# A decoder layer on eight cores: TensorE products on real data inside two waits, and a new order of VectorE's work around the residual

## The chip, the cores and the metric

The kernel runs on the eight cores of one Trainium2 chip. Each core computes 128 of the 1,024 output rows; the cores share nothing but the inputs, and each reads all the weights. The metric is the device time of one execution in microseconds, that of the slowest core.

## The reference

One layer: a token mixer of two branches (native sparse attention and retention), merged by gates and projected; then a SwiGLU feed-forward net (FFN). Both are wrapped in RMSNorm before and after. What matters here is the seam between the two:

```python
mix = (m_a * (y_a @ w_branch_a[l]) + m_b * (y_r @ w_branch_b[l])) @ w_out[l]
x = x + _rmsnorm(mix, g_post_mix[l])
h = _rmsnorm(x, g_pre_ffn[l])
f = (jax.nn.silu(h @ w_ffn_gate[l]) * (h @ w_ffn_up[l])) @ w_ffn_down[l]
x = x + _rmsnorm(f, g_post_ffn[l])
```

The model width is 1,024 and the FFN's is 2,816.

## The kernel before, in words

Matrix products keep float32 accuracy by splitting each operand in a high and a low part: `matmul3` issues three products, high by high, low by high and high by low, each of 128 x 512. The weights come in blocks of 128 x 2048 (1 MB), numbered in the order of use, `B_FFN` being the first of the FFN. A block takes one DMA into a slot of a ring (seven slots in this stage), a copy on ScalarE for the high part (`split_act`, line 284) and a subtraction on VectorE for the low part (`split_dve`, line 327). TensorE (PE) uses a block in 12 products, and then its slot is free for the next transfer, which SyncE issues in the order of the blocks.

Every engine works through an order that is written out by hand (`stage4_pe`, `stage4_act`, `stage4_dve`), and waits on semaphores. The FFN's input is normalised late: `h2` (in the trace `x_mid_gained`) is the row after the residual times the gain, not yet scaled by its own root mean square; the scale `tot[:, 9:10]` is applied to the FFN's gate and up products. The work at the seam is:

- `h2` in two halves of 512 columns: VectorE lines 1723 to 1732. It needs the product of two gains, which GpSimd makes at line 1783 once its DMAs have landed.
- for each half PE transposes it (`turn_rows(4, ...)` and `turn_rows(5, ...)`, shown at line 1498), ScalarE copies the high part (`rows_act`, line 1518), VectorE subtracts for the low part (`rows_dve`, line 1523), and PE multiplies it (`rows_project_pe`).
- `x2` (`x_mid`), the residual itself: VectorE lines 1735 and 1739. ScalarE squares and sums it (line 1648), VectorE takes the mean (line 1743), ScalarE the root (line 1650), VectorE the reciprocal (line 1745).
- Each FFN step j takes two blocks for gate and up, then silu (ScalarE, line 1659), the product with the up part (VectorE, line 1753), a transpose (`ffn_turn_pe`), its high and low parts (lines 1682 and 1686), and one block of the down projection (`ffn_down_pe`). `GATE_UP[0]` is blocks B_FFN and B_FFN+2, `GATE_UP[1]` is B_FFN+1 and B_FFN+3, `GATE_UP[2]` is B_FFN+4 and B_FFN+5.

ScalarE's order at the seam, which the diff leaves as it is: high parts of B_FFN+3 and B_FFN+4, the high part of the rows of half 1, then

```python
act.wait_ge(x_mid, 2)
act.wait_ge(o_sq, 2)
nc.scalar.activation(junk4[:], x2[:], ACT.Square, accum_out=tot[:, 6:7]).then_inc(h_sq, 1)
act.wait_ge(h_ms, 1)
nc.scalar.activation(tot[:, 8:9], tot[:, 7:8], ACT.Sqrt).then_inc(h_rms, 1)
split_act(act, B_FFN + 5)
```

Of the kernel before, what the change touches and what calls it, by code (L numbers as in the profile page):

```python
# [49 lines left out]
B_WO, B_FFN = B_WA + 4, B_WA + 8  # L50
# [45 lines left out]
def layer(nc, xt_d, x_d, w_d, const_d, rope_d, pad_d, gain_d, out_d):  # L96
    with ExitStack() as ctx:
# [169 lines left out]
        def n_mult(b):  # L267
            return b - 4
# [55 lines left out]
        def split_dve(dve, b):  # L324
            wait_hi(dve, b)
            hi, lo = split_of(b)
            nc.vector.tensor_tensor(lo, raw_of(b), hi.bitcast(F32), ALU.subtract).then_inc(block_lo, 1)  # L327
# [42 lines left out]
        def state_pe(pe, c):  # L370

            pe.wait_ge(kp_lo, c + 1)
            pe.wait_ge(xs_lo, c + 1)
            for f in range(KC):
                i = KC * c + f
                if i >= 3:
                    pe.wait_ge(g_added, i - 2)
                at = slice(f * P, (f + 1) * P)
                matmul3(ps[:, 5 + i % 3, :], xsh[:, at], xsl[:, at], kph[:, c % 2, :], kpl[:, c % 2, :],
                        True, True).then_inc(g_done, 1)  # L380

        def first_chunks_pe(pe):

# [1136 lines left out]
        def rows_dve(dve, i):  # L1520
            hi, lo, bank = turned_of(i)
            dve.wait_ge(tr_hi, i + 1)
            nc.vector.tensor_tensor(lo, bank, hi.bitcast(F32), ALU.subtract).then_inc(tr_lo, 1)  # L1523

        def rows_project_pe(pe, which, b, bank, half, k0=0, k1=4):

            if which == "att":
                pe.wait_ge(att_y, HEADS // 4 * (half + 1))
                hi, lo = turned[1]
            else:  # L1530
                pe.wait_ge(tr_lo, TURNED[which][1] + half + 1)
                hi, lo = turned[TURNED[which][0]]

            project_pe(pe, ps[:, bank, :], hi, lo, b - half, HALF, 4, 4 * half + k0, 4 * half + k1)
# [9 lines left out]
        def gate_up_bank(j):  # L1544
            return 2 + j % 3
# [28 lines left out]
        def stage4_pe(pe):  # L1574
            def turn_rows(i, done, src):
                pe.wait_ge(done, i % 2 + 1)
                rows_pe(pe, i, src)

            pe.wait_ge(att_exp, 3 * HEADS)
            pv_pe(pe, PV_GROUPS - 1)
            rows_project_pe(pe, "att", B_WA, 4, 0)
            rows_project_pe(pe, "att", B_WA + 1, 5, 0)
            rows_project_pe(pe, "att", B_WA + 2, 4, 1)
            rows_project_pe(pe, "att", B_WA + 3, 5, 1, 0, 3)
            turn_rows(2, mixed, mix)
            rows_project_pe(pe, "att", B_WA + 3, 5, 1, 3, 4)
            mix_whole_pe(pe, B_WO, 6)
            turn_rows(3, mixed, mix)  # L1590
            mix_whole_pe(pe, B_WO + 1, 7)
            rows_project_pe(pe, "mix", B_WO + 2, 6, 1)
            rows_project_pe(pe, "mix", B_WO + 3, 7, 1)
            turn_rows(4, h_row, h2)
            rows_project_pe(pe, "h", B_FFN, gate_up_bank(0), 0)
            turn_rows(5, h_row, h2)
            rows_project_pe(pe, "h", B_FFN + 1, gate_up_bank(1), 0)
            rows_project_pe(pe, "h", B_FFN + 2, gate_up_bank(0), 1)
            rows_project_pe(pe, "h", B_FFN + 3, gate_up_bank(1), 1)
            for j in range(2, FCH):  # L1600
                if j >= 3:
                    pe.wait_ge(f_hid, j - 2)
                for half in range(2):
                    rows_project_pe(pe, "h", GATE_UP[j][half], gate_up_bank(j), half)
                ffn_turn_pe(pe, j - 2)
                if j >= 3:
                    ffn_down_pe(pe, j - 3)
            for j in (FCH - 2, FCH - 1):
                ffn_turn_pe(pe, j)
                ffn_down_pe(pe, j - 1)  # L1610
            ffn_down_pe(pe, FCH - 1)
# [88 lines left out]
        def stage4_dve(dve):  # L1700
            def splits(blocks):
                for b in blocks:
                    if b not in POOL_SPLITS:
                        split_dve(dve, b)

            def half(g):
                return slice(g * HALF, (g + 1) * HALF)

            splits(range(ATT_SPLITS.stop, B_WO))
            dve.wait_ge(m_sig, 1)  # L1710
            for g in range(2):
                dve.wait_ge(multiplied, n_mult(B_WA + 2 + g))
                nc.vector.tensor_tensor(ps[:, 4 + g, :], ps[:, 4 + g, :], mlog[:, half(g)], ALU.mult).then_inc(a_out, 1)
                dve.wait_ge(a_out, g + 1)
                dve.wait_ge(b_out, 1)
                nc.vector.tensor_tensor(mix[:, half(g)], ps[:, 4 + g, :], tb[:, half(g)], ALU.add).then_inc(mixed, 1)
            split_dve(dve, B_WO + 2)
            rows_dve(dve, 3)
            splits((B_WO + 3, B_FFN))

            half_mean_dve(dve, 0, o_sq, o_ms)
            dve.wait_ge(x_gained, 2)
            nc.vector.tensor_tensor(ps[:, 4, :], ps[:, 6, :], gain[:, 1, half(0)], ALU.mult).then_inc(o_gain, 1)
            rows_rstd_dve(dve, 0, o_rms, o_rs)
            dve.wait_ge(o_gain, 1)
            nc.vector.scalar_tensor_tensor(out=h2[:, half(0)], in0=ps[:, 4, :], scalar=tot[:, 5:6],
                                           in1=xg[:, half(0)], op0=ALU.mult, op1=ALU.add).then_inc(h_row, 1)
            nc.vector.scalar_tensor_tensor(out=ps[:, 5, :], in0=ps[:, 7, :], scalar=tot[:, 5:6],
                                           in1=gain[:, 1, half(1)], op0=ALU.mult, op1=ALU.mult).then_inc(o_nrm, 1)
            rows_dve(dve, 4)  # L1730
            dve.wait_ge(o_nrm, 1)
            nc.vector.tensor_tensor(h2[:, half(1)], ps[:, 5, :], xg[:, half(1)], ALU.add).then_inc(h_row, 1)
            splits((B_FFN + 1, B_FFN + 2))
            for g in range(2):
                nc.vector.scalar_tensor_tensor(out=x2[:, half(g)], in0=ps[:, 6 + g, :], scalar=tot[:, 5:6],
                                               in1=gain[:, 0, half(g)], op0=ALU.mult, op1=ALU.mult).then_inc(o_nrm, 1)
            for g in range(2):
                dve.wait_ge(o_nrm, g + 2)
                nc.vector.tensor_tensor(x2[:, half(g)], x2[:, half(g)], xown[:, half(g)], ALU.add).then_inc(x_mid, 1)
            rows_dve(dve, 5)  # L1740
            split_dve(dve, B_FFN + 3)
            dve.wait_ge(h_sq, 1)
            nc.vector.tensor_scalar(tot[:, 7:8], tot[:, 6:7], 1.0 / D, EPS, ALU.mult, ALU.add).then_inc(h_ms, 1)
            dve.wait_ge(h_rms, 1)
            nc.vector.reciprocal(tot[:, 9:10], tot[:, 8:9]).then_inc(h_rs, 1)
            splits(range(B_FFN + 4, B_FFN + 6))
            dve.wait_ge(h_rs, 1)
            for j in range(FCH):
                splits(ffn_splits(j))
                dve.wait_ge(f_silu, j + 1)  # L1750
                if j >= 2:
                    dve.wait_ge(f_t, j - 1)
                nc.vector.scalar_tensor_tensor(out=hd[:, j % 2, :], in0=ps[:, gate_up_bank(j), 256:512], scalar=tot[:, 9:10],
                                               in1=sg[:, j % 2, :], op0=ALU.mult, op1=ALU.mult).then_inc(f_hid, 1)
                if j >= 2:
                    hidden_lo_dve(dve, j - 2)
            for j in (FCH - 2, FCH - 1):
                split_dve(dve, NB - FCH + j)
                hidden_lo_dve(dve, j)
            for g in range(2):  # L1760
                dve.wait_ge(e_sq, g + 1)
                if g == 0:
                    half_mean_dve(dve, 10, e_sq, e_ms)
                    dve.wait_ge(end_loaded, 16)
                nc.vector.tensor_tensor(y[:, half(g)], ps[:, 6 + g, :], gain[:, 2, half(g)], ALU.mult).then_inc(e_gain, 1)
            rows_rstd_dve(dve, 10, e_rms, e_rs)
            for g in range(2):
                dve.wait_ge(e_gain, g + 1)
                nc.vector.scalar_tensor_tensor(out=y[:, half(g)], in0=y[:, half(g)], scalar=tot[:, 15:16],
                                               in1=x2[:, half(g)], op0=ALU.mult, op1=ALU.add).then_inc(e_y, 1)  # L1770
# [170 lines left out]
```

## Time and profile before

| | |
|---|---|
| median of 3 runs | 504.32 us (504.03 to 504.76) |
| profiled execution | 505.94 us |
| its span, slowest core (core 4) | 504.1 us (cores: 496.5 to 504.1) |
| PE busy | 465.6 us, 92% |
| PE weight load busy | 389.4 us, 77% |
| VectorE (DVE) busy | 351.5 us, 70% |
| ScalarE (ACT) busy | 310.7 us, 62% |
| GpSimd (POOL) busy | 241.2 us, 48% |
| DMA | 93.08 MB, mean 185 GB/s |

The profile is one execution; its span runs from the first to the last instruction of a core. A timeline row has start, duration, engine, source line and operation, the tile written and the tiles read, and in brackets how long the engine was idle before it and what released it. PEclk is the granted clock of TensorE as a part of full speed. PE rows give the modelled duration of a product; products overlap, so the distance between two starts is the cost of one.

### The profile page before, as it was taken

The page shows a single profiled execution, that of the slowest core. Times are in us where ns is not written, and L with a number is a line of the kernel's source. Part 1 is how long each engine was busy: PE and PEld are TensorE (multiplying, and loading weights), DVE is VectorE, ACT ScalarE, POOL GpSimd, SP SyncE. Part 2 cuts the span into 40 slices and gives each one's busy share as a digit, 9 for nine tenths or more (in the row PEclk, how much of TensorE's full clock was granted, in tenths as well). Part 3 has the DMA queues.
Part 4 walks back from the last instruction along what each step waited for, and adds up shares of the span by engine and source line. Part 5 has one row for each costly group of instructions (what it writes and reads, how often), then busy time and mean ns, then how long its engine had stood idle before and what let it go on. Part 6 is the DMA issues. An engine that isn't in the chain of part 4 may idle for free.

```text
span 504.1 us, 6784 instructions; the slowest of 8 cores (496.5 to 504.1 us)
## 1 busy us (share of the span) xinstructions
PE 465.6 (92%) x2461; PEld 389.4 (77%) x2461; DVE 351.5 (70%) x522; ACT 310.7 (62%) x496; POOL 241.2 (48%) x223
## 2 busy tenths in 40 slices
PE   0988999999999989999979999999989699999995
PEld 0766888888887869998858888888775477888774
DVE  1658657456346978875775777677667799888784
ACT  2556343343225475777979788787775758666682
POOL 1249747446344318949496888585971300000000
PEclk9999999999999989999987999999999799999999
DMA  7966220220125599924221422444569999999971
GB/s 166 299 243 239 84 85 1 85 83 1 42 80 187 171 294 286 298 105 166 85 92 77 145 106 94 158 168 168 183 234 310 368 297 317 333 343 341 345 267 42
DMA packets 15617, 93.08 MB, mean 185 GB/s; under 512 B 2016, under 2 KB 2144, under 8 KB 6240
## 3 DMA queue, kind: packets, MB, share of 16 engines
q1 hardware_dynamic: 14400, 88.67, 52.1%
q0 software_dynamic: 1184, 3.98, 3.2%
q8 instruction: 20, 0.33, 0.3%
q14 instruction: 13, 0.11, 0.1%
HBM read 90.25 MB, written 0.52 MB: 180 GB/s over the span
## 4 chain that ended last, share of the span: by engine, by line
PE 55%; DVE 13%; DMA 12%; ACT 10%; issue 4%; POOL 3%; SPq 2%; DVEq 0%; ACTq 0%; POOLq 0%
PE ps L331 15%; PE ps L333 14%; PE ps L332 14%; DMA rope_tables<-rope 4%; DMA w_raw_ring<-weights 4%; DVE w_lo_ring L327 4%; DMA gain_rows<-gains 3%; PE ps L1248 2%; PE ps L1230 2%; ACT w_hi_ring L284 2%; DVE probs_T_lo_even L1308 2%; ACT w_hi_ring L290 2%; PE ps L1209 1%; PE ps L755 1%; DVE neg_max L1406 1%
## 5 line engine op out<-in xcount | busy, mean ns | idle before, releaser
L327 DVE TENSOR_TENSOR w_lo_ring<-w_raw_ring,w_hi_ring 128x2048 fp32r<-128x2048 f32 (+1 forms) x34 | 80.8, 2390 | 16.3 <-ACT w_hi_ring L284 16.2
L284 ACT ACTIVATE w_hi_ring<-w_raw_ring 128x2048 fp32r<-128x2048 f32 (+1 forms) x37 | 68.9, 1874 | 22.1 <-DMA w_raw_ring<-weights 22.1
L314 POOL TENSOR_TENSOR w_lo_ring<-w_raw_ring,w_hi_ring 128x1024 fp32r<-128x1024 f32 x30 | 71.3, 2390 | 0.9 <-ACT w_hi_ring L290 0.5
L331 PE MATMUL ps<-w_hi_ring,x_T_hi_odd 128*128 128x512 f32 (+2 forms) x172 | 65.6, 381 | 2.6 <-DVE w_lo_ring L327 2.6
L332 PE MATMUL ps<-w_hi_ring,x_T_lo_odd 128*128 128x512 f32 (+2 forms) x172 | 64.4, 375 | 0.0
L333 PE MATMUL ps<-w_lo_ring,x_T_hi_odd 128*128 128x512 f32 (+2 forms) x172 | 64.3, 374 | 0.0
L545 DVE SCALAR_TENSOR_TENSOR ret_state_pre<-ps,const_table,ret_state_pre 128x512 f32<-128x512 f32 x48 | 33.1, 751 | 30.2 <-PE ps L333 30.2
L331 PE MATMUL ps<-w_hi_ring,x_T_hi_even 128*128 128x512 f32 x64 | 25.6, 401 | 15.2 <-DVE w_lo_ring L561 13.3
L331 PEld LDWEIGHTS ps<-w_hi_ring,x_T_hi_odd 128*128 128x128 f32 x172 | 33.5, 195 | 8.0 <-DVE w_lo_ring L327 3.4
L1308 DVE TENSOR_TENSOR probs_T_lo_even<-ps,probs_T_hi_even 128x512 fp32r<-128x512 f32 x32 | 22.0, 686 | 24.0 <-ACT probs_T_hi_even L1302 24.0
L1431 POOL TENSOR_TENSOR probs_win_cmp<-probs_win_cmp,row_weight 128x640 f32<-128x640 f32 (+1 forms) x32 | 24.1, 776 | 29.7 <-DVE row_weight L1422 29.6
L331 PE MATMUL ps<-w_hi_ring,rows_T_hi 128*128 128x512 f32 x88 | 36.4, 414 | 1.8 <-DVE rows_T_lo L1523 1.4
L333 PEld LDWEIGHTS ps<-w_lo_ring,x_T_hi_odd 128*128 128x128 f32 x172 | 33.4, 194 | 5.8
L332 PEld LDWEIGHTS ps<-w_hi_ring,x_T_lo_odd 128*128 128x128 f32 x172 | 33.3, 194 | 4.6
L332 PE MATMUL ps<-w_hi_ring,rows_T_lo 128*128 128x512 f32 x88 | 35.1, 399 | 0.0
L333 PE MATMUL ps<-w_lo_ring,rows_T_hi 128*128 128x512 f32 x88 | 35.0, 398 | 0.0
L290 ACT ACTIVATE w_hi_ring<-w_raw_ring 128x1024 fp32r<-128x1024 f32 x30 | 31.7, 1060 | 1.9 <-DMA w_raw_ring<-weights 1.9
L1308 DVE TENSOR_TENSOR probs_T_lo_odd<-ps,probs_T_hi_odd 128x512 fp32r<-128x512 f32 (+1 forms) x32 | 17.6, 554 | 13.8 <-ACT probs_T_hi_odd L1302 13.7
L331 PEld LDWEIGHTS ps<-w_hi_ring,x_T_hi_even 128*128 128x128 f32 x64 | 12.3, 193 | 18.1 <-issue 13.3
L333 PE MATMUL ps<-w_lo_ring,x_T_hi_even 128*128 128x512 f32 x64 | 25.4, 397 | 0.0
L332 PE MATMUL ps<-w_hi_ring,x_T_lo_even 128*128 128x512 f32 x64 | 25.4, 397 | 0.0
L327 DVE TENSOR_TENSOR w_lo_last<-w_raw_last,w_hi_last 128x2048 fp32r<-128x2048 f32 x10 | 22.8, 2287 | 1.5 <-ACT w_hi_last L284 1.5
(333 smaller groups left out, 1346.8 us busy)
## 6 DMA issues: line engine op xcount, KB each, us to landing
w_raw_ring<-weights SPq DMA_DIRECT2D x51, 1024.0 KB, 7.4
w_raw_last<-weights SPq DMA_DIRECT2D x11, 1024.0 KB, 10.8
w_raw_late<-weights SPq DMA_DIRECT2D x6, 1024.0 KB, 10.6
x_rows<-x SPq DMA_DIRECT2D x8, 512.0 KB, 3.7
x_T_raw<-x_T SPq DMA_DIRECT2D x6, 512.0 KB, 4.6
w_raw_ring<-weights SPq DMA_DIRECT2D x4, 512.0 KB, 10.4
w_raw_more<-weights SPq DMA_DIRECT2D x2, 1024.0 KB, 9.4
gain_rows<-gains POOLq DMA_DIRECT2D x3, 512.0 KB, 9.1
```

What stands on the lines that cost most here:

```text
L284: nc.scalar.activation(split_of(b)[0], raw_of(b), ACT.Copy).then_inc(block_hi, 1)
L290: done = nc.scalar.activation(split_of(b)[0][:, at], raw_of(b)[:, at], ACT.Copy)
L314: done = nc.gpsimd.tensor_tensor(lo[:, at], raw_of(b)[:, at], hi[:, at].bitcast(F32), ALU.subtract)
L327: nc.vector.tensor_tensor(lo, raw_of(b), hi.bitcast(F32), ALU.subtract).then_inc(block_lo, 1)
L331: nc.tensor.matmul(out, xh_, wh_, start=first, stop=False)
L332: nc.tensor.matmul(out, xl_, wh_, start=False, stop=False)
L333: return nc.tensor.matmul(out, xh_, wl_, start=False, stop=last)
L545: nc.vector.scalar_tensor_tensor(out=G[:, f, :], in0=ps[:, 5 + i % 3, :], scalar=g, in1=G[:, f, :], op0=ALU.mult, op1=ALU.add).then_inc(g_ ...
L1230: mm = nc.tensor.transpose(ps[0:w, T_BANK + s % 2, j * P:(j + 1) * P], (Ps if kind == "sel" else Pw)[:, p % 3, kb * P:kb * P + w], ident)
L1248: mm = nc.tensor.matmul(ps[:, O_BANK, at].rearrange("p (a n) -> p a n", a=2), v, part[u % 2][0:w, :, j * P:(j + 1) * P], start=g in (0, 2) ...
L1308: nc.vector.tensor_tensor(ptl[u % 2][:, s % 2, 0:w], ps[:, T_BANK + s % 2, 0:w], pth[u % 2][:, s % 2, 0:w].bitcast(F32), ALU.subtract).the ...
L1431: done = nc.gpsimd.tensor_tensor(x, x, w, ALU.mult)
```

## The change

PE gets a helper that issues n products of rows that are in memory already (`turned[0]`, the transposed mix rows) into the bank that block B_FFN will write, with nothing reading the result. Eight stand ahead of the transposes of half 0, four behind them. VectorE makes the low rows of half 1 and the low parts of blocks B_FFN+3 and B_FFN+4 ahead of the residual's four instructions, where they stood behind them. The order of ScalarE, GpSimd and SyncE is as before.

```diff
+        def keep_busy_pe(bank, x, n):
+
+            for _ in range(n):
+                nc.tensor.matmul(ps[:, bank, :], x[:, 0, :], x[:, 0:4, :], start=True, stop=True)
...
             rows_project_pe(pe, "mix", B_WO + 3, 7, 1)
+            keep_busy_pe(gate_up_bank(0), turned[0][0], 8)
             turn_rows(4, h_row, h2)
+            keep_busy_pe(gate_up_bank(0), turned[0][0], 4)
             rows_project_pe(pe, "h", B_FFN, gate_up_bank(0), 0)
...
             splits((B_FFN + 1, B_FFN + 2))
+            rows_dve(dve, 5)
+            splits((B_FFN + 3, B_FFN + 4))
             for g in range(2):
                 nc.vector.scalar_tensor_tensor(out=x2[:, half(g)], in0=ps[:, 6 + g, :], scalar=tot[:, 5:6],
                                                in1=gain[:, 0, half(g)], op0=ALU.mult, op1=ALU.mult).then_inc(o_nrm, 1)
             for g in range(2):
                 dve.wait_ge(o_nrm, g + 2)
                 nc.vector.tensor_tensor(x2[:, half(g)], x2[:, half(g)], xown[:, half(g)], ALU.add).then_inc(x_mid, 1)
-            rows_dve(dve, 5)
-            split_dve(dve, B_FFN + 3)
             dve.wait_ge(h_sq, 1)
             nc.vector.tensor_scalar(tot[:, 7:8], tot[:, 6:7], 1.0 / D, EPS, ALU.mult, ALU.add).then_inc(h_ms, 1)
             dve.wait_ge(h_rms, 1)
             nc.vector.reciprocal(tot[:, 9:10], tot[:, 8:9]).then_inc(h_rs, 1)
-            splits(range(B_FFN + 4, B_FFN + 6))
+            split_dve(dve, B_FFN + 5)
```

## Rows read from the trace of the kernel before

**Rows 1.** Spans of the cores, with the mean granted clock of TensorE.

```profile
core 4: 504.1 us, clock 0.979
```

**Rows 2.** Chain that ended last, core 4, ahead of the seam (start, us, what).

```profile
391.62 4.30 POOL gain_rows L1783
```

**Rows 3.** Timeline of PE, core 4, from the transposes to the first down product.

```profile
397.56 1.11 PE L1498 MATMUL ps<-const_table,x_mid_gained 128*128 128x128 f32 x4 [2.85 <-DVE x_mid_gained L1726]
400.09 0.79 PE L331 MATMUL ps<-w_hi_ring,rows_T_hi 128*128 128x512 f32 x1 [1.41 <-DVE rows_T_lo L1523]
...
404.05 0.39 PE L331 MATMUL ps<-w_hi_ring,rows_T_hi 128*128 128x512 f32 x1
...
404.74 0.60 PE L1498 MATMUL ps<-const_table,x_mid_gained 128*128 128x128 f32 x4
...
413.78 0.39 PE L331 MATMUL ps<-w_hi_last,rows_T_hi 128*128 128x512 f32 x1
...
416.50 0.39 PE L331 MATMUL ps<-w_hi_last,rows_T_hi 128*128 128x512 f32 x1
...
425.77 0.50 PE L331 MATMUL ps<-w_hi_ring,ffn_hidden_T_hi 128*128 128x512 f32 x1 [0.44 <-DVE ffn_hidden_T_lo L1686]
```

**Rows 4.** Windows of core 4 (busy us of each engine, clock, DMA share, GB/s).

```profile
402.00:404.00 2.00, 2.00 (x6) 1.61 (x5) 2.00 (x2) 0.91 (x1) 0.00 (x0) 0.51 1.00 397
404.00:406.00 2.00, 2.00 (x12) 1.64 (x12) 2.00 (x3) 0.60 (x1) 0.00 (x0) 1.00 0.75 309
```

**Rows 5.** Timeline of VectorE, core 4.

```profile
399.35 0.69 DVE L1523 TENSOR_TENSOR rows_T_lo<-ps,rows_T_hi 128x512 fp32r<-128x512 f32 x1 [1.17 <-ACT rows_T_hi L1518]
...
400.55 4.49 DVE L327 TENSOR_TENSOR w_lo_ring<-w_raw_ring,w_hi_ring 128x2048 fp32r<-128x2048 f32 x2
404.95 1.41 DVE L1735 SCALAR_TENSOR_TENSOR x_mid<-ps,row_stats,gain_rows 128x512 f32<-128x512 f32 x2
406.27 1.28 DVE L1739 TENSOR_TENSOR x_mid<-x_mid,x_own 128x512 f32<-128x512 f32 x2
407.47 0.69 DVE L1523 TENSOR_TENSOR rows_T_lo<-ps,rows_T_hi 128x512 fp32r<-128x512 f32 x1
...
410.69 0.16 DVE L1745 RECIPROCAL row_stats<-row_stats 128x1 f32<-128x1 f32 x1 [0.27 <-ACT row_stats L1650]
...
417.91 2.29 DVE L327 TENSOR_TENSOR w_lo_ring<-w_raw_ring,w_hi_ring 128x2048 fp32r<-128x2048 f32 x1
```

**Rows 6.** Timeline of ScalarE, core 4.

```profile
407.59 1.06 ACT L1648 ACTIVATE out_rows<-x_mid 128x1024 f32<-128x1024 f32 x1 [1.61 <-DVE x_mid L1739]
408.56 0.18 ACT L1648 ACTIVATION_READ_ACCUMULATOR out_rows<-x_mid 128x1 f32 x1
410.45 0.20 ACT L1650 ACTIVATE row_stats<-row_stats 128x1 f32<-128x1 f32 x1 [1.71 <-DVE row_stats L1743]
410.56 1.91 ACT L284 ACTIVATE w_hi_last<-w_raw_last 128x2048 fp32r<-128x2048 f32 x1
...
415.96 1.91 ACT L284 ACTIVATE w_hi_ring<-w_raw_ring 128x2048 fp32r<-128x2048 f32 x1
```

**Rows 7.** Core 4's last part: PE's timeline, the chain, a window.

```profile
483.26 0.47 PE L331 MATMUL ps<-w_hi_ring,rows_T_hi 128*128 128x512 f32 x1 [0.29 <-DVE w_lo_ring L327]
...
486.94 0.50 PE L331 MATMUL ps<-w_hi_ring,ffn_hidden_T_hi 128*128 128x512 f32 x1 [0.46 <-DVE ffn_hidden_T_lo L1686]
...
468.05 13.85 DMA w_raw_ring<-weights
...
480.00:485.00 5.00, 4.71 (x21) 3.58 (x21) 3.42 (x2) 3.87 (x5) 0.00 (x0) 1.00 1.00 375
```

**Rows 8.** PE partly idle: a window of core 4; PE's timeline and a window, core 0.

```profile
364.00:368.00 4.00, 2.98 (x24) 2.59 (x23) 1.75 (x3) 3.16 (x7) 4.00 (x3) 1.00 1.00 365
...
392.03 0.66 PE L1498 MATMUL ps<-const_table,x_mid_gained 128*128 128x128 f32 x4 [2.15 <-DVE x_mid_gained L1726]
...
394.00:396.00 2.00, 1.91 (x5) 1.52 (x6) 2.00 (x3) 2.00 (x2) 0.00 (x0) 0.55 1.01 315
```

## The prediction

> **What bounds the kernel now.** I read the spans of the cores first: the time is that of the slowest core, and core 4 with 504.1 us is the one profiled [rows 1]. The profiled execution took 505.94 us, so 1.8 us lie around its span; the median of the runs shown is 504.32 us, 1.6 us below that execution. I make the sum as a shift of core 4 and put it on the median.
>
> Next the chain of work that ended last. Ahead of the change it runs through a late DMA of gains and GpSimd's product of them [rows 2]; neither is touched. The reader is then to see in PE's timeline [rows 3] that PE waits 2.85 us for the first half of the scaled rows, transposes it, waits 1.41 us for its low rows, and then stands in dense products up to 425.77, where it waits 0.44 us for VectorE's `ffn_hidden_T_lo`. One block is 12 products and 2.72 us at the full clock (413.78 to 416.50). The windows [rows 4] show the granted clock at 0.51 (the 1.2 GHz level) in 402:404, behind those waits, and at 1.00 (2.4 GHz) again from 404. The nine product starts from 400.09 to 404.05 take 3.96 us where full clock would take 2.04: 1.9 us are lost, and 0.51 on the transposes (1.11 against 0.60 in rows 3).
>
> But is PE the bound there? VectorE's timeline [rows 5] says no: from the low rows at 399.35 to 425 its instructions stand back to back, with 0.27 us idle at 410.69. PE at 425.77 waits for VectorE. So the start of the down products is set by VectorE together with ScalarE, whose high parts feed it [rows 6]. Behind it PE is dense to the end but for two short waits at 483.26 and 486.94 [rows 7]. Whatever moves 425.77 moves the end, less those waits.
>
> **The change, part by part.**
>
> *The 8 and 4 products.* At full clock one costs 0.227 us (2.72 over 12), so 1.82 and 0.91 us. They lie in waits of 2.85 and 1.41 us [rows 3], so I cost them at nothing. At the lower clock (0.43 us each) four would cost 1.7 and be 0.3 us late. Do they keep the clock? No row shows this pattern. The nearest are, on one side, core 4 at 364:368 with PE busy 2.98 of 4 us at clock 1.00, and on the other core 0 at 394:396, clock 0.55 behind a wait of 2.15 us and transposes [rows 8]. With the products PE has no gap above about 1.2 us (396.4 to 397.56), so I take the value near the first row: clock stays. Bounds: nothing gained, or all 2.4 us of PE time gained.
>
> *What a warm PE gives by itself.* Transposes end 0.51 us earlier, so the low rows of half 0 and all VectorE work behind them start 0.51 us earlier. The 1.9 us on products give slack to PE only, since VectorE is what sets 425.77, apart from letting the second transposes come 2.4 us earlier (404.74 becomes 402.3), in time for the next step.
>
> *rows 5 and splits +3 and +4 ahead of x_mid.* VectorE makes the rows directly behind splits +1 and +2 at 404.95 - 0.51 = 404.44. Their high half needs only transposes (402.3) and ScalarE, whose splits +3 and +4 are done by then, so it is there. PE gets `rows_T_lo` for half 1 at 405.1 in place of 408.16, and split +3 at 407.3 before its block wants it at 408.2. PE therefore runs 2.5 to 2.9 us ahead of before, up to the end of block +4 at about 413.8.
>
> *What becomes late: x_mid.* It ended at 406.27 + 1.28 = 407.55 [rows 5]. Ahead of it now stand the low rows (0.69, some 0.6 start to start) and two splits (4.40 for two, 400.55 to 404.95). So it ends at 407.55 + 0.60 + 4.40 - 0.51 = 412.04. ScalarE is waiting in order for exactly this: the Square (1.06 + 0.18, 1.15 us in all) [rows 6], then VectorE's 128x1 step (0.15 to 0.16), the Sqrt (0.20, and the next instruction 0.11 behind its start), and only then the high part of block B_FFN+5, which is queued behind the Sqrt at line 1651. Before, the Square lay under VectorE's split +3; now nothing covers it. High part +5 starts at 412.04 + 0.04 + 1.15 + 0.04 + 0.15 + 0.03 + 0.11 = 413.56, where it was 410.56: **3.0 us later**.
>
> *What follows from that.* Low part +5 is 1.91 + 0.04 + 2.29 behind, at 417.8. PE is there at 413.8, waits about 4.0 us, and starts block +5 1.3 us later than before (416.50). Behind it ScalarE's own chain is fixed: high +6, table load, silu, high +7 at 415.96 [rows 6], on which VectorE's low part at 417.91 waited already. It shifts by the same 3.0, and VectorE then runs without a gap to `ffn_hidden_T_lo`: down products at 425.77 + 3.0 = 428.8. PE's own path: block +5 from 417.8, at the lower clock as after the earlier wait (another 1.9 us), then two blocks and two turns (2.72 + 0.36 each): 428.6. So VectorE's 428.8 decides, with PE 0.2 us behind in slack.
>
> *To the end.* After 428.8 PE's work is the same. The two late waits, 0.29 + 0.46 = 0.75 us, come from weights that arrive too late: the chain at the end goes through a transfer of 13.85 us and the DMA engines stand at a share of 1.00 [rows 7]. A PE that is 3.0 us later finds those weights ready, as transfers don't wait for it as long as enough are queued. Slots of +0 to +4 come free 2.4 to 2.9 us earlier, those from +5 on 3 us later, which I take as even for the DMA. Sum: -0.51 + 0.60 + 4.40 - 1.49 = +3.0 (1.49 is what the old order gave away: the Square's chain waited behind a split till 410.56 where it could have gone at 407.55 + 1.52), less 0.75 = **+2.25 us**: 506.5 us. Bounds: all of it hidden but 1.0 us in the low case (505.3), nothing hidden (507.3).
>
> **Rivals.**
>
> *The clock falls in spite of the products* (a few products, idle between them, transposes): then the second transposes stay at 404.74, their low rows come about 1.3 us behind them at 406.0, x_mid ends at 406.0 + 0.6 + 4.4 + 2.6 = 413.6, and high +5 starts at 415.1: +4.5, less 0.75 = +3.8, 508.1 us. For it: core 0 fell behind a first wait of only 2.15 us [rows 8]. Against it: rows 8's 364:368. I give it 0.17.
> By the Trainium skill (TensorE: Matmul & The Clock Gate, Part 4: PE-mode transpose) transposes do not count for the clock's monitor as other products do. By that rule the four transposes in the middle would help nothing and this rival gains; the trace agrees so far as core 0's clock fell around its transposes.
>
> *The products win, the late x_mid costs nothing* (the other side). Place: the wait for block +5. If high part +5 were ready by 411, PE would keep its 2.4 us and VectorE nothing beyond 0.51. Price: between -0.5 and -2.4, so 501.9 to 503.8. It decides if x_mid to the low part of +5 takes under 1.8 us; the rows add up to 5.7 us. I give it 0.06.
>
> *The DMA is the bound, so that a late PE costs nothing.* For it: share 1.00 at 480:485 [rows 7]. Against it: only 0.75 us of PE's waits are of that kind on core 4. All of 3.0 us would have to be covered: 504.3 us, chance 0.08.
>
> *The DMA queue runs dry.* PE's wait puts 6 to 9 us between the releases of the slots of +4 and +5, where it was 2.7, and the queue must live on what is outstanding. If the stream falls behind by more than 2.2 us nothing is absorbed, and the end is +3 to +4: 507.3 to 508.3. Chance 0.12.
>
> **How the numbers follow.** Forecast 0.57 for 506.5 (its own range 505.3 to 507.3), clock lost 0.17, queue dry 0.12, hidden 0.08, faster 0.06. Leaving out the last two and the upper edge of the second gives 505.1 to 508.3. A change within 0.2% (1.0 us) is what a measurement of this kernel can't tell from none: faster 0.06, same 0.09, slower 0.85.
>
> **What would show it.** After: clock 1.00 on all cores from the mix products through block B_FFN; `rows_T_lo` of half 1 right behind two splits; the Square 4 to 5 us later on core 4 and the high part of block +5 3 us later; PE idle about 4 us ahead of the first product of block +5 with the low clock behind it; the first down product 3 us later; the two late waits gone. I am wrong if PE's wait at +5 is under 2 us, if a VectorE gap of the old order was hiding somewhere I count as dense, or if late weight waits in the other cores absorb more than core 4's 0.75.

## The result and the profile after

The change made the kernel slower. The median went from 504.80 us (504.03 to 505.81, six runs) to 508.29 us (506.42 to 508.74, six runs); the ratio of the runs is 1.0062, 95% interval 1.0042 to 1.0081, so 2.1 to 4.1 us, about 3.1. The prediction said 506.5 us in a range of 505.1 to 508.3. The measured median lies at the very upper edge of that range, above the 507.3 that the prediction gave for "nothing hidden"; but the forecast was put on 504.32 us, the median of three runs, and a shift of 3.1 us from there gives 507.4.

In some executions here, and in all those of `e1` and `e2` below, two or more neighbouring cores had a lower clock through the FFN and the time was longer; such executions are left out, so the ratios of `e1` (1.0152) and `e2` (1.0268) are not used, and the same kernels stand again as `e5` and `e11`.

The time of one execution also moves by several microseconds with the arrival of the gains ahead of the seam [rows 2], which differs from core to core: before, `h2` starts between 389.4 and 397.0 us. I therefore read two lengths on each core, which that arrival does not touch: from the start of the first half of `h2` on VectorE to the first down product on PE ("seam"), and from there to the end of the core's span ("rest").

PE on core 4 after the change, the rows that answer to [rows 3]:

```profile
396.97 0.66 PE L1503 MATMUL ps<-const_table,x_mid_gained 128*128 128x128 f32 x4 [1.07 <-DVE x_mid_gained L1733]
399.05 0.51 PE L331 MATMUL ps<-w_hi_ring,rows_T_hi 128*128 128x512 f32 x1 [0.49 <-DVE rows_T_lo L1528]
...
401.91 0.60 PE L1503 MATMUL ps<-const_table,x_mid_gained 128*128 128x128 f32 x4
...
417.39 0.76 PE L331 MATMUL ps<-w_hi_last,rows_T_hi 128*128 128x512 f32 x1 [3.97 <-DVE w_lo_last L327]
...
428.20 0.50 PE L331 MATMUL ps<-w_hi_ring,ffn_hidden_T_hi 128*128 128x512 f32 x1 [0.41 <-DVE ffn_hidden_T_lo L1693]
```

The reader is to see that the two old waits are nearly filled, block B_FFN runs from 399.05 to 401.91 without a cold product, and then a new wait of 3.97 us stands ahead of block B_FFN+5. VectorE on core 4, against [rows 5]:

```profile
398.30 0.69 DVE L1528 TENSOR_TENSOR rows_T_lo<-ps,rows_T_hi 128x512 fp32r<-128x512 f32 x1 [0.71 <-ACT rows_T_hi L1523]
...
403.90 0.68 DVE L1528 TENSOR_TENSOR rows_T_lo<-ps,rows_T_hi 128x512 fp32r<-128x512 f32 x1
...
410.23 1.28 DVE L1748 TENSOR_TENSOR x_mid<-x_mid,x_own 128x512 f32<-128x512 f32 x2
412.72 0.15 DVE L1750 TENSOR_SCALAR row_stats<-row_stats 128x1 f32<-128x1 f32 x1 [1.22 <-ACT out_rows L1655]
413.15 0.16 DVE L1752 RECIPROCAL row_stats<-row_stats 128x1 f32<-128x1 f32 x1 [0.27 <-ACT row_stats L1657]
414.95 2.29 DVE L327 TENSOR_TENSOR w_lo_last<-w_raw_last,w_hi_last 128x2048 fp32r<-128x2048 f32 x1 [1.64 <-ACT w_hi_last L284]
...
420.33 2.29 DVE L327 TENSOR_TENSOR w_lo_ring<-w_raw_ring,w_hi_ring 128x2048 fp32r<-128x2048 f32 x1 [0.50 <-ACT w_hi_ring L284]
```

VectorE, which had one gap of 0.27 us here before, now has four: 1.22 for the Square, 0.27 for the root, 1.64 for the high part of +5 and 0.50 for that of +7. ScalarE shows why, against [rows 6]:

```profile
402.54 0.60 ACT L1523 ACTIVATE rows_T_hi<-ps 128x512 fp32r<-128x512 f32 x1 [0.31 <-PE ps L1503]
411.54 1.06 ACT L1655 ACTIVATE out_rows<-x_mid 128x1024 f32<-128x1024 f32 x1 [8.39 <-DVE x_mid L1748]
...
413.02 1.90 ACT L284 ACTIVATE w_hi_last<-w_raw_last 128x2048 fp32r<-128x2048 f32 x1
```

It stands for 8.39 us with the high part of +5 queued behind what it waits for. The windows of core 4 (busy us of PE, weight load, VectorE, ScalarE, GpSimd; clock; DMA share; GB/s):

```profile
398.00:400.00 2.00, 1.51 (x7) 0.93 (x6) 1.70 (x3) 2.00 (x2) 0.00 (x0) 1.00 1.02 338
...
418.00:420.00 2.00, 2.00 (x6) 1.60 (x5) 1.83 (x2) 1.99 (x3) 0.00 (x0) 0.50 1.00 422
420.00:422.00 2.00, 2.00 (x10) 1.55 (x9) 1.67 (x1) 2.00 (x3) 0.00 (x0) 0.85 0.33 139
422.00:424.00 2.00, 2.00 (x10) 1.64 (x10) 2.00 (x3) 2.00 (x2) 0.00 (x0) 1.00 0.44 115
```

The clock is 1.00 where it was low before, and 0.50 behind the new wait. The DMA share falls to 0.33 and 0.44 for 4 us: SyncE issues the next transfer only when PE has finished a block, and here it waited up to 8.1 us for that.

The seam on the eight cores: 28.55 us on five and 28.9 to 29.0 on three before, 32.03 to 32.55 after; on average 28.7 and 32.1. On core 4, h2 starts at 396.17 after and at 396.76 before, so 32.03 against 29.01: **3.02 us longer**. The rest is 76.7 to 78.7 us before and 76.0 to 76.9 after, on average 77.6 and 76.3.

### The profile page after: what moved, and what is told of

Read it like the earlier page. It is cut to its first block, busy times and chain, and to the rows that moved or that the text cites. A ratio compares the mean times of both kernels' runs of the same rounds, so it can differ in the third digit from the quotient of the medians.

```text
span 504.6 us, 6808 instructions; the slowest of 8 cores (497.4 to 504.6 us)
## 1 busy us (share of the span) xinstructions
PE 465.8 (92%) x2473; PEld 391.1 (78%) x2473; DVE 350.3 (69%) x522; ACT 310.8 (62%) x496; POOL 240.5 (48%) x223
## 4 chain that ended last, share of the span: by engine, by line
PE 64%; DVE 11%; DMA 11%; ACT 7%; POOL 3%; issue 3%; SPq 2%; DVEq 0%; ACTq 0%; POOLq 0%
PE ps L331 17%; PE ps L332 17%; PE ps L333 17%; DMA rope_tables<-rope 4%; DMA gain_rows<-gains 3%; PE ps L1253 3%; DMA w_raw_ring<-weights 3%; PE ps L1235 3%; DVE w_lo_ring L327 2%; PE ps L1214 2%; PE ps L1211 1%; PE ps L760 1%; DVE probs_T_lo_even L1313 1%; ACT w_hi_ring L290 1%; DVE neg_max L1411 1%
## 5 line engine op out<-in xcount | busy, mean ns | idle before, releaser
L327 DVE TENSOR_TENSOR w_lo_ring<-w_raw_ring,w_hi_ring 128x2048 fp32r<-128x2048 f32 (+1 forms) x34 | 78.9, 2338 | 12.4 <-ACT w_hi_ring L284 12.2
L331 PE MATMUL ps<-w_hi_ring,rows_T_hi 128*128 128x512 f32 x88 | 35.3, 401 | 0.5 <-DVE rows_T_lo L1528 0.5
L333 PE MATMUL ps<-w_lo_ring,rows_T_hi 128*128 128x512 f32 x88 | 34.4, 391 | 0.0
L332 PE MATMUL ps<-w_hi_ring,rows_T_lo 128*128 128x512 f32 x88 | 34.4, 390 | 0.0
```

What stands on the lines that cost most here:

```text
L331: nc.tensor.matmul(out, xh_, wh_, start=first, stop=False)
L332: nc.tensor.matmul(out, xl_, wh_, start=False, stop=False)
L333: return nc.tensor.matmul(out, xh_, wl_, start=False, stop=last)
```

## The experiments

Ratios are to the kernel before, run on the same chip. The traces of before and after give no chip; `e1` to `e4` ran on one chip, `e5` to `e7` on a second, `e8` to `e11` on a third. Where the time of the slowest core is too coarse I also give the *mean span*: the spans of all eight cores, averaged over all executions that are compared, with two standard errors.

**e1 and e5: the products alone.** VectorE's order is that of before; the transposes of half 0 get the 8 products ahead of them and the 4 behind.

```diff
+            keep_busy_pe(gate_up_bank(0), turned[0][0], 8)
             turn_rows(4, h_row, h2)
+            keep_busy_pe(gate_up_bank(0), turned[0][0], 4)
```

> The kernel before with the 8 and 4 products alone, VectorE's order as it was. My theory (VectorE sets the first down product, the late x_mid makes the loss): clock 1.00 through block B_FFN, no wait ahead of block +5, the first down product about 0.5 us earlier measured from the first h2 half, the new slack of PE lost in waits there; time 0 to 0.5 us below before. Rival A (the products themselves cost, by current or by being late): slower than before by 1 us or more. Rival B (PE is the bound at the seam): 1.9 to 2.4 us faster.

> The kernel before with the 12 products alone, once more, since its first runs had two neighbouring cores at a lower clock from the start of the dense part on. My theory as before: from the start of the first half of h2 to the first down product 28.55 us on every core, where the kernel before has 28.55 to 29.0; time 0 to 0.5 us below before. Rival (the products cost): 1 us or more above.

`e5` gives 1.0007 (0.9990 to 1.0025): no difference is shown. In `e1`'s profile the seam is 28.54 to 28.56 us on four cores, and in `e5`'s on two (on the others see below). That is what five of the eight cores of before had already, as their first transposes ran warm (0.66 us); only the three cores with cold transposes (0.98 to 1.12 us) had 0.3 to 0.5 us to gain. The expected wait is there too (core 0 of `e5`, PE, then windows):

```profile
400.09 0.50 PE L331 MATMUL ps<-w_hi_ring,rows_T_hi 128*128 128x512 f32 x1 [0.48 <-DVE rows_T_lo L1528]
408.21 0.50 PE L331 MATMUL ps<-w_hi_ring,rows_T_hi 128*128 128x512 f32 x1 [1.89 <-DVE rows_T_lo L1528]
```

```profile
408.00:410.00 2.00, 1.79 (x6) 1.47 (x7) 2.00 (x2) 0.74 (x2) 0.00 (x0) 0.78 0.97 401
410.00:412.00 2.00, 2.00 (x6) 1.54 (x6) 1.73 (x4) 1.55 (x2) 0.00 (x0) 0.50 1.03 430
```

What I had not expected: behind this wait the clock fell, and on six of the eight cores of `e5` the seam is then 29.44 to 29.52 us, 0.9 longer than my 28.55. The products had only moved the cold stretch: there PE, not VectorE, is last at the first down product, with no wait left. Rival B (2 us gained) is out: what the products save, VectorE's low rows at their old place take back. Rival A (1 us or more lost) is not quite: the interval ends at 1.3 us, and the mean span is 0.6 us longer than before (0.1 to 1.2), as the seam is on average (29.2 against 28.7). So the products alone cost a little, by the clock's fall behind the wait that they make longer.

**e2 and e11: the order alone.** The changed kernel without the helper and its two calls.

> The changed kernel without its 12 products, only VectorE's new order. My theory: the clock falls as before (0.5 in block B_FFN), the second transposes come 2.4 us later than in the changed kernel, low rows of half 1 and x_mid about 1.5 us later, high +5 about 4.5 us later than before: 4.5 us less what the late waits absorb, so 3.3 to 4.5 us above before and 0.5 to 1.5 above the changed kernel. Rival (the order costs nothing, the products do): as before within 0.5 us.

> VectorE's new order without the 12 products once more, since two neighbouring cores had a lower clock in its first profile. From h2 to the first down product 32.8 to 33.8 us again, 0.8 to 1.8 more than with the products; time 0.5 to 1.8 us above the changed kernel, 3.5 to 5 above before.

`e11` gives 1.0062 (1.0032 to 1.0092), the same ratio as the whole change has, where I expected 0.5 to 1.8 us more; the interval leaves 1.5 us open either way. The mean span is 3.9 us longer than before (3.4 to 4.4). In the traces the seam is 32.7 to 34.4 us on the eight cores of `e11` and 32.8 to 33.8 on the six undisturbed cores of `e2`, so 0.7 to 2.4 us longer than the 32.0 us with the products. Core 6 of `e11`, PE and the window of block B_FFN:

```profile
401.14 0.80 PE L331 MATMUL ps<-w_hi_ring,rows_T_hi 128*128 128x512 f32 x1 [1.41 <-DVE rows_T_lo L1523]
420.53 0.47 PE L331 MATMUL ps<-w_hi_last,rows_T_hi 128*128 128x512 f32 x1 [3.51 <-DVE w_lo_last L327]
```

```profile
402.00:404.00 2.00, 2.00 (x6) 1.52 (x6) 2.00 (x2) 0.16 (x1) 0.00 (x0) 0.50 0.95 332
```

So the order by itself makes the whole loss, and the products shorten its seam; that they also shorten its time is not shown.

**e3: one line moved in ScalarE.**

```diff
             rows_act(act, 5)
+            split_act(act, B_FFN + 5)
             act.wait_ge(x_mid, 2)
...
             nc.scalar.activation(tot[:, 8:9], tot[:, 7:8], ACT.Sqrt).then_inc(h_rms, 1)
-            split_act(act, B_FFN + 5)
```

> The changed kernel with one line moved: ScalarE makes the high part of block +5 ahead of its wait for x_mid. VectorE's order stays, so its 1.2 us wait for the Square stays too. My theory: VectorE's low part +5 starts at the reciprocal, 1.65 us earlier than in the changed kernel, high +6, the table load, silu and high +7 move up by 1.9 us; PE's wait ahead of +5 falls from 3.96 to about 2.2 us, the end comes 1.7 to 1.9 us earlier than in the changed kernel: 1 to 1.5 us above before. Rival (the late silu, not block +5, is what costs): less than 0.5 us gained. Rival (the cold clock behind the wait costs): the gain is over 3 us if the clock stays up, under 1 if it falls all the same.

Measured 1.0019 (0.9988 to 1.0049), about 1 us above before, which is within its noise. The seam is 30.24 to 30.25 us on all eight cores, 1.8 less than after the change, as expected. VectorE on core 4:

```profile
414.42 0.16 DVE L1752 RECIPROCAL row_stats<-row_stats 128x1 f32<-128x1 f32 x1 [0.27 <-ACT row_stats L1658]
414.50 2.27 DVE L327 TENSOR_TENSOR w_lo_last<-w_raw_last,w_hi_last 128x2048 fp32r<-128x2048 f32 x1
```

The gap of 1.64 us ahead of the low part of +5 is gone, and the gaps of 1.22 and 0.27 us ahead of it stand as they were. PE's wait ahead of +5 is 2.21 us.

**e4: the new wait filled.** 14 more products ahead of block +5, into bank 1.

```diff
                 for half in range(2):
+                    if j == 2 and half == 1:
+                        keep_busy_pe(1, turned[0][0], 14)
                     rows_project_pe(pe, "h", GATE_UP[j][half], gate_up_bank(j), half)
```

> The changed kernel with 14 more such products (3.2 us) in PE's new wait ahead of block +5, into a bank that nothing reads. It tells what the lower clock behind that wait costs. My theory (VectorE's chain decides at the first down product, PE's cold products only just keep pace): clock 1.00 in block +5, which ends 1.9 us earlier, and 0 to 0.5 us off the end, the rest shown as a longer wait ahead of the first down product. Rival (the cold products are the loss): 1.5 to 1.9 us faster than the changed kernel.

1.0066 (1.0044 to 1.0088), no better than the change; I had expected 0 to 0.5 us off. Core 4, PE and a window:

```profile
413.39 0.47 PE L331 MATMUL ps<-w_hi_last,rows_T_hi 128*128 128x512 f32 x1 [0.79 <-DVE w_lo_last L327]
424.22 0.50 PE L331 MATMUL ps<-w_hi_ring,ffn_hidden_T_hi 128*128 128x512 f32 x1 [1.93 <-DVE ffn_hidden_T_lo L1695]
```

```profile
414.00:416.00 2.00, 2.00 (x11) 1.64 (x10) 1.84 (x2) 1.99 (x3) 0.00 (x0) 1.00 0.91 356
```

The clock is full behind the wait, and PE waits 1.93 us more for `ffn_hidden_T_lo`. The seam is 32.05 to 32.06 us on six cores, within 0.03 of the 32.03 to 32.04 that six cores have in the change. There the cold stretch behind the new wait costs nothing: VectorE's chain decides, as the prediction had it. In the changed kernel two other cores (1 and 3) stay at the lower clock for about 6 us and have no wait left at the first down product, with seams of 32.55 and 32.20; how much of their 0.2 to 0.5 us is the clock's is not shown.

**e6: one low part earlier.** Before plus products, and `hidden_lo_dve(dve, 0)`, the low part of the first hidden step, between the low parts of +8 and +9.

> The kernel before with the 12 products, and VectorE's ffn_hidden_T_lo of step 0 made between the low parts of blocks +8 and +9, ahead of one split and one hidden product. If VectorE's order alone held the first down product back, it comes once PE has done block +7: PE still waits for the low rows of half 1 at their old place (1.9 us), so 28.0 us behind h2 in place of 28.55, and the time is 0.5 to 1.0 us below before. Rival (the split of +9 is then late for PE, given back): no change.

The seam is 27.86 to 27.90 us on five cores, but 29.43 to 29.48 on the other three, those where the clock fell behind the 1.9 us wait. The time is 1.0006 (0.9986 to 1.0025): not the gain I expected.

**e7: the order that the trace asks for.**

```diff
             splits((B_FFN + 1, B_FFN + 2))
             rows_dve(dve, 5)
-            splits((B_FFN + 3, B_FFN + 4))
+            split_dve(dve, B_FFN + 3)
...
+            split_dve(dve, B_FFN + 4)
             dve.wait_ge(h_sq, 1)
...
             rows_act(act, 5)
+            splits(range(B_FFN + 5, B_FFN + 7))
             act.wait_ge(x_mid, 2)
...
-            split_act(act, B_FFN + 5)
```

The low part of the first hidden step stands between +8 and +9, as in `e6`.

> The changed kernel with what its trace lacks: ScalarE makes the high parts of +5 and +6 ahead of its wait for x_mid, VectorE makes x_mid between the low parts of +3 and +4 (in place of behind both), and ffn_hidden_T_lo of step 0 stands between the low parts of +8 and +9. My theory: low rows of half 1 early as in the changed kernel, the Square covered by the low part of +4, no wait of PE above 1.3 us at the seam, the first down product 26.6 us behind h2 (32.0 in the changed kernel, 28.55 to 29.0 before); late waits may grow, as PE now runs ahead of the DMA; so 1.0 to 2.4 us below before and 4 to 5.5 below the changed kernel. Rival (the DMA is the bound of the whole FFN, a PE ahead of it waits later for all it gained): within 0.5 us of before, with late waits of 2 us or more.

0.9983 (0.9963 to 1.0004): 4 us better than the change in ratio, and 0.9 us better than before, where I expected 1.0 to 2.4; the interval just takes in no gain. The mean span settles it: 501.15 us against 502.05, so 0.9 us shorter (0.4 to 1.4). The seam is 26.86 to 26.96 us on five cores (27.3 to 27.9 on three), about 1.6 us less than before, so somewhat over half of that reaches the end. The rest is 78.8 to 79.9 us. Core 7 of `e7`, PE's late part:

```profile
468.93 0.50 PE L331 MATMUL ps<-w_hi_last,ffn_hidden_T_hi 128*128 128x512 f32 x1 [0.77 <-DVE ffn_hidden_T_lo L1694]
...
478.03 0.50 PE L331 MATMUL ps<-w_hi_ring,ffn_hidden_T_hi 128*128 128x512 f32 x1 [0.32 <-DVE ffn_hidden_T_lo L1694]
481.80 0.50 PE L331 MATMUL ps<-w_hi_ring,ffn_hidden_T_hi 128*128 128x512 f32 x1 [0.49 <-DVE ffn_hidden_T_lo L1694]
485.86 0.50 PE L331 MATMUL ps<-w_hi_late,ffn_hidden_T_hi 128*128 128x512 f32 x1 [0.83 <-DVE ffn_hidden_T_lo L1694]
```

These four are 2.4 us of waits late in the FFN. It is tempting to call them the price of being early, but `e5` and `e6`, on the same chip and with longer seams, have nearly the same rest (77.4 to 80.5 and 77.7 to 79.9 us) and the same kind of waits (up to 2.7 us on a core). Against `e5` the seam of `e7` is on average 2.1 us shorter and its rest 0.5 longer.

**e8, e9, e10: a quarter less DMA.** Three kernels, e7, before and after, in which the transfers from FFN block +8 on bring 1536 of 2048 columns; the remaining 512 are filled from values on the chip, so part of the weights is not the reference's.

```diff
-            sp.dma_start(raw_of(b), w_d[b, :, 0:BLOCK_WIDTH[b]]).then_inc(raw_loaded[SLOT[b]], 16)
+            part = 1536 if b >= B_FFN + 8 else BLOCK_WIDTH[b]
+            sp.dma_start(raw_of(b)[:, 0:part], w_d[b, :, 0:part]).then_inc(raw_loaded[SLOT[b]], 16)
```

> The reordered kernel (e7), but each transfer from FFN block +8 on brings 1536 of 2048 columns, a quarter less; the other 512 columns are made from values on the chip (one more small instruction on ScalarE and on VectorE for each block), so the result is not the reference's. If the DMA takes back what e7 gains at the seam: first down product 26.9 us behind h2 as in e7, late waits 0 in place of 0.4 to 2.4 us, and 76.2 to 76.5 us from there to the end in place of 78.8 to 79.9; so 3 us faster than e7 and 2 us faster than e9. Rival (something else makes the late waits, VectorE's or ScalarE's pace): they stay.

> The kernel before with the same shorter transfers from block +8 on. Theory: first down product 28.55 to 29.0 us behind h2 as before, no late waits, 76.2 to 76.5 us to the end in place of 76.7 to 78.7: 1 to 2 us faster than before. Rival: as before.

> The changed kernel with the same shorter transfers. It had no late waits left, so theory: nothing moves, first down product 32.0 us behind h2, 76.2 us to the end, time of the changed kernel within 0.3 us; against e9 it is 3.0 to 3.5 us slower, the full price of the seam with nothing absorbed. Rival (the changed kernel is also held by the DMA): it gains like e9.

| kernel | ratio (95%) | seam, us | rest, us |
|---|---|---|---|
| e9, before | 0.9958 (0.9939 to 0.9978) | 28.68 to 28.70, one core 29.15 | 76.0 to 76.3 |
| e10, after | 1.0038 (1.0014 to 1.0061) | 32.17 to 32.28, one core 32.68 | 76.0 to 76.2 |
| e8, e7's order | 0.9931 (0.9906 to 0.9956) | 26.87 to 27.05, one core 27.89 | 76.0 to 76.2 |

With the DMA out of the way the rest is the same in all three, no late wait is left, and the times follow the seam: e10 less e9 is 3.5 us of seam and 0.0080 of ratio (4.1 us), e9 less e8 is 1.7 us on average and 0.0027 (1.4 us). In mean span the two differences are 3.4 (2.9 to 3.9) and 2.0 us (1.4 to 2.6). So it is the transfers that make the late waits, in the order of before and in that of e7, and without them all of a seam, lost or gained, reaches the end. With all bytes `e7` kept 0.9 us (0.4 to 1.4) of its seam, so some 0.7 us went back. What stays open is how much of e10's gain against the changed kernel (1.0038 against 1.0062) is real: the intervals overlap, and the rows say that it had little to gain. These three also carry one small extra instruction a block on ScalarE and VectorE; the seams of e9 and e10 are 0.14 us above the originals', that of e8 is not.

## Why the prediction came out as it did

**The seam.** Right on core 4, to a few hundredths: 3.0 us forecast for the first down product, 3.02 measured. Each link is in the rows: high +5 at 413.02, 16.85 us behind h2's start where it was 13.80 (3.05 later); PE's wait 3.97 against about 4.0; `rows_T_lo` of half 1 right behind the two splits. `e3` removes one link and the seam falls by 1.8 us; `e4` shows that VectorE and not the cold PE decides; `e11` that the loss is there without the products. Two details were off without harm: VectorE does have a gap on its way to the down products (0.50 us, for the high part of +7, on which the prediction has it waiting), and the cold block +5 costs PE 1.6 us (417.39 to 421.72, less 2.72) in place of 1.9. For the kernel as a whole the seam was undersized: the 0.51 us saved on cold transposes were to be had on three cores alone, so the average seam grew by 3.4 us.

**The clock.** Full through block B_FFN on all cores, as the prediction took it. The rule on transposes that it cites from the Trainium skill (TensorE: Matmul & The Clock Gate, Part 4: PE-mode transpose) made no difference that shows here: with four transposes between the 8 and the 4 products the granted clock stayed at 1.00 (window 398:400 above). No run leaves out the 4 products or the 8, so which of them keep it is open.

**The slack that absorbs.** This term was off the most. The prediction took 0.75 us of late waits on core 4 and called the rest of the FFN unchanged. Core 4 had a third late wait, which rows 7 leave out:

```profile
471.22 0.47 PE L331 MATMUL ps<-w_hi_late,rows_T_hi 128*128 128x512 f32 x1 [0.20 <-DVE w_lo_late L327]
```

The rest of core 4 fell by 2.03 us (78.33 to 76.30), of which the three waits are 0.95; what makes up the other 1.1 is not shown. Over the eight cores the rest fell by 1.3 us on average, between nothing and 2.6 on each. So both terms of the sum were too small for the whole chip, the seam by 0.4 us and what is absorbed by about 0.6. The difference, 3.4 less 1.3 or 2.1 us, comes out near the forecast of 2.25 partly because the two errors cancel, and that much is luck. It is also one execution of each kernel. The six timed ones of each say 3.1 us, with an interval of 2.1 to 4.1 that holds both 2.25 and "nothing absorbed" (3.4); why their middle lies a microsecond above the traces is open.

**The rivals.** The clock did not fall in the changed kernel ahead of block +5, but `e2` and `e11` are that rival run by itself: seam 33.42 on core 4 of `e11`, where the rival's 4.5 us on top of 29.01 give 33.5. The DMA queue did run short (shares 0.33 and 0.44), but the late waits are gone all the same (one of 0.42 us is left on one core of eight), so that rival's time, 507.3 to 508.3, came near for another reason. "The DMA is the bound, so that a late PE costs nothing" was wrong: the mean seam's 3.4 us cost 3.1, and with a quarter less DMA all of it. The other way it is part right: of the 1.6 us that `e7` is early, about 0.9 were kept.

## What to carry to other kernels

When an instruction is moved back on one engine, look at what is queued in order behind whoever waits for it on the *other* engines: here four instructions moved on VectorE held a weight copy on ScalarE that had nothing to do with them. Filling a wait of PE with products keeps its clock, but it pays only if PE is the one that the next meeting point waits for. And where a later stage waits now and then for something else, here the DMA, a shift reaches the end less what those waits take or give: read them for each core, not for one, and look at a second execution.

## What the hardware showed that I had not expected

- A wait of 1.89 us in an otherwise dense stretch was followed by a fall of the granted clock on six of eight cores in `e5` (0.50 in 410:412 on core 0) and on three of eight in `e6`, with the same program on every core. In `e3`, behind a wait of 2.20 to 2.23 us, it fell on cores 0, 3 and 5 and stayed at full speed through block +5 on the others. So the length of a wait of about 2 us doesn't say by itself whether the clock falls.
- GpSimd and VectorE seem to hold each other up. This was seen in the rows of before and not tested: two low parts that take 4.49 us elsewhere took 6.59 us on core 4 while GpSimd made its two products, and those two, of the same size, took 2.35 and 4.29 us.

```profile
387.10 6.59 DVE L327 TENSOR_TENSOR w_lo_ring<-w_raw_ring,w_hi_ring 128x2048 fp32r<-128x2048 f32 x2
...
386.98 2.35 POOL L1780 TENSOR_TENSOR x_own_gained<-x_own,gain_rows 128x1024 f32<-128x1024 f32 x1 [10.96 <-DMA x_own<-x]
391.62 4.29 POOL L1783 TENSOR_TENSOR gain_rows<-gain_rows 128x1024 f32<-128x1024 f32 x1 [2.28 <-DMA gain_rows<-gains]
```
